# Normalising x by tokens and turning it on TensorE in the opening of an eight-core encoder block

### What does this kernel compute?

```python
mod = (silu(c) @ w_ada + b_ada).reshape(B, 3, 3, 1024)
shift, scale, gate = mod[:, :, 0], mod[:, :, 1], mod[:, :, 2]
h = rms_norm(x, g_norm[0]) * (1 + scale[:, 0]) + shift[:, 0]
x = x + 0.5 * (1 + gate[:, 0]) * swiglu(h, w_ffn1_in, w_ffn1_out)    # 2816 hidden
h = rms_norm(x, g_norm[1]) * (1 + scale[:, 1]) + shift[:, 1]
x = x + (1 + gate[:, 1]) * hybrid_mixer(h, ...)    # chunked attention beside a short convolution
h = rms_norm(x, g_norm[2]) * (1 + scale[:, 2]) + shift[:, 2]
x = x + 0.5 * (1 + gate[:, 2]) * swiglu(h, w_ffn2_in, w_ffn2_out)
x = rms_norm(x, g_final)
```

### What does the change do?

x is loaded as five tiles of 128 tokens by 1,024 channels. ScalarE squares and sums each tile, GpSimd raises to the power, VectorE multiplies the tile by it, TensorE transposes it in eight blocks, and VectorE and ScalarE each copy half out of PSUM into the rows of h. ScalarE then scales and shifts a row in one instruction and makes the high halves in two more. The high halves of the weight blocks stand ahead of the rows, and the order of the first products is another. x by channels is loaded into the same memory later, behind weight chunk 5.

```diff
@@ SyncE
-            for i, (a, b) in enumerate(X_LOADS):
-                sp.dma_start(x[:, a * T:b * T], xw[:, a * T:b * T]).then_inc(x_in[i], 16)
+            for t in range(TT):
+                sp.dma_start(x_tok[:, t * D:(t + 1) * D], xt[t]).then_inc(tok_in[t], 16)
             for t in range(ADA_SLOTS):
                 load_ada(t)
-                if t in (1, 3):
+                if t % 2:
                     load_chunk(t // 2)
-            load_chunk(2)
-            load_chunk(3)
             for t in range(ADA_SLOTS, ADA_START):
                 load_ada(t)
+                if t == ADA_SLOTS + 1:
+                    load_chunk(3)
             for c in range(4, FC + PIECES - MX):
+                if c == 6:
+                    sp.wait_ge(tok_mm, 2 * TT)
+                    for i in range(X_PARTS):
+                        a = slice(i * KD * T // X_PARTS, (i + 1) * KD * T // X_PARTS)
+                        sp.dma_start(x[:, a], xw[:, a]).then_inc(x_in, 16)
@@ GpSimd
-            power(0, 0, TT)
+            for t in range(TT):
+                token_power(t)
@@ ScalarE
+            def token_square(t):
+                act.wait_ge(tok_in[t], 16)
...
+                nc.scalar.activation(tok_junk[t % 2][:], x_tok[:, t * D:(t + 1) * D], ACT.Square, accum_out=ss[:, t:t + 1])\
+                    .then_inc(tok_sq_done, 1)
+            def token_rows(t):
+                act.wait_ge(tok_mm, 2 * t + 2)
+                dst, src = turned_x(t, 1)
+                nc.scalar.copy(dst, src).then_inc(rows_act, 1)
-            def first_high(i):
...
-            def shifted_h(i):
...
+            def first_row(i):
                 k = K_ORDER[i]
                 row = h_f[:, k * T:(k + 1) * T]
+                if i == 0:
+                    act.wait_ge(rows_dve, TT)
+                act.wait_ge(*mod_of(0, SCALE, k))
+                act.wait_ge(*mod_of(0, SHIFT, k))
+                nc.scalar.activation(row, row, ACT.Identity, bias=mcol(0, SHIFT, k), scale=mcol(0, SCALE, k))\
+                    .then_inc(hf_done, 1)
+                act.wait_ge(hf_done, i + 1)
+                for e in range(2):
+                    nc.scalar.copy(h_operand(k, e)[0], hf(k, e)).then_inc(op_hi_done, 1)
...
+            token_square(0)
+            token_square(1)
+            token_square(2)
+            token_rows(0)
+            token_square(3)
+            token_rows(1)
+            token_rows(2)
+            token_square(4)
+            token_rows(3)
             split_hi(0)
             split_hi(1)
...
+            token_rows(4)
+            for i in range(KD):
+                if 1 <= i <= 3:
+                    split_hi(2 * i)
+                    split_hi(2 * i + 1)
+                first_row(i)
             split_hi(8)
             split_hi(9)
@@ VectorE
+            def token_norm(t):
+                dve.wait_ge(tok_pow_done, t + 1)
+                xt_t = x_tok[:, t * D:(t + 1) * D]
+                nc.vector.tensor_scalar(xt_t, xt_t, rinv[:, t:t + 1], None, ALU.mult).then_inc(tok_norm_done, 1)
-            def first_scaled(i):
...
-                nc.vector.scalar_tensor_tensor(h_f[:, k * T:(k + 1) * T], xk(k), mcol(0, SCALE, k), r, ALU.mult, ALU.mult)\
-                    .then_inc(hf_mul, 1)
...
+            dve.wait_ge(crow_mm, 1)
+            nc.vector.tensor_copy(s_row[:], pair[3][:]).then_inc(sc_done, 1)
+            token_var(0)
+            token_norm(0)
+            token_var(1)
+            token_norm(1)
+            token_var(2)
+            token_norm(2)
+            token_rows(0)
+            token_var(3)
+            token_norm(3)
+            token_rows(1)
+            token_rows(2)
+            token_var(4)
+            token_rows(3)
+            token_norm(4)
             linked()
             dve.wait_ge(sc_done, 1)
             ada_sum(0)
+            token_rows(4)
             ada_sum(1)
             split_lo(0)
+            split_lo(1)
             first_low(0)
             ada_sum(2)
             ada_sum(3)
+            for i in range(1, KD):
+                if i < 4:
+                    split_lo(2 * i)
+                    split_lo(2 * i + 1)
+                if i < KD - 1:
+                    ada_sum(2 * i + 2)
+                first_low(i)
+                if i < KD - 1:
+                    ada_sum(2 * i + 3)
...
+                    if p == 0 and m == 0:
+                        dve.wait_ge(x_in, 16 * X_PARTS)
@@ TensorE
             for t in range(TT):
-                mm = nc.tensor.matmul(bank[6][:, t:t + 1], acc[:, t * P:(t + 1) * P], ones[:, 0:1], start=True, stop=True)
-            mm.then_inc(stat_mm, 1)
-            spread_rstd(0, 0, TT, pair[3])
+                pe.wait_ge(tok_norm_done, t + 1)
...
+                for k in range(KD):
+                    mm = nc.tensor.transpose(pair[TURN_PAIR[t]][:, k * P:(k + 1) * P],
+                                             x_tok[:, t * D + k * P:t * D + (k + 1) * P], ident[:])
+                    if k % KH == KH - 1:
+                        mm.then_inc(tok_mm, 1)
...
-            for j0 in (0, 2):
-                for i in range(2):
-                    for j in (j0, j0 + 1):
-                        first_units(i, j)
-            for i in range(2, KD):
+            for i, j in ((0, 0), (1, 0), (0, 1), (1, 1), (2, 0), (2, 1), (0, 2), (1, 2), (2, 2), (3, 0), (3, 1), (3, 2),
+                         (0, 3), (1, 3), (2, 3), (3, 3)):
+                first_units(i, j)
+            for i in range(4, KD):
                 for j in range(4):
-                    mm = first_units(i, j)
...
+                    first_units(i, j)
```

More of the change, by code:

```diff
@@ L166, with build @@
 SM_COLS = 99 + KD
-X_LOADS = ((0, 2), (2, 4), (4, 6), (6, 7), (7, 8))
+X_PARTS = 4
+TURN_PAIR = (0, 1, 2, 0, 3)
 ROW_W, ROW_B, ROW_GA, ROW_GC, ROW_COLS = 0, 3 * DA, 4 * DA, 5 * DA, 6 * DA
-def build(nc, xw, w_ada, small, rows, weights, bias_rows, mask, out):
+def build(nc, xw, xt, w_ada, small, rows, weights, bias_rows, mask, out):
     KB = 1024
@@ L182, in build @@
     x = at("x", KD * T, F32, 0)
+    x_tok = at("x_tok", TT * D, F32, 0)
     R_H = 20 * KB
@@ L206, in build @@
     rstd = at("rstd", T, F32, R_T + 8 * KB)
+    tok_junk = [at(f"tok_junk{i}", D, F32, R_T + 8 * KB + i * 4 * KB) for i in range(2)]
     h_tmp = [at("h_tmp0", T, F32, R_T + 8 * KB + 2560), at("h_tmp1", T, F32, R_T + 5632)]
@@ L302, in build @@
                                                ("small_in", "rows_in", "gf_in", "mask_in", "bias_in"))
-        x_in = [sem(f"x_in{i}") for i in range(len(X_LOADS))]
+        tok_in = [sem(f"tok_in{t}") for t in range(TT)]
+        x_in = sem("x_in")
+        tok_sq_done, tok_var_done, tok_pow_done, tok_norm_done, tok_mm, rows_dve, rows_act = (
+            sem(n) for n in ("tok_sq_done", "tok_var_done", "tok_pow_done", "tok_norm_done", "tok_mm", "rows_dve", "rows_act"))
         raw_in = [sem(f"raw_in{i}") for i in range(RAW)]
@@ L315, in build @@
                                                              ("stat_mm", "var_done", "pow_done", "spread_mm", "rstd_done"))
-        hf_mul, hf_done, op_hi_done, op_ready = (sem(n) for n in ("hf_mul", "hf_done", "op_hi_done", "op_ready"))
+        hf_done, op_hi_done, op_ready = (sem(n) for n in ("hf_done", "op_hi_done", "op_ready"))
         t_pool, t_dve, t_hi_done, t_ready = (sem(n) for n in ("t_pool", "t_dve", "t_hi_done", "t_ready"))
@@ L451, in hf, with turned_x @@
             return h_f[:, a:a + HALF]
+        def turned_x(t, e):
+            src = pair[TURN_PAIR[t]][:, e * BANK:(e + 1) * BANK].rearrange("p (k c) -> p k c", k=KH)
+            dst = h_f[:].rearrange("p (k c) -> p k c", k=KD)[:, e * KH:(e + 1) * KH, t * P:(t + 1) * P]
+            return dst, src
         def window_sums(pair_i):
@@ L531, in power, with token_power @@
                 nc.gpsimd.tensor_tensor(rinv[:, a:b], var[:, a:b], mhalf[:, a:b], ALU.pow).then_inc(pow_done, 1)
+            def token_power(t):
+                pool.wait_ge(tok_var_done, t + 1)
+                nc.gpsimd.tensor_tensor(rinv[:, t:t + 1], var[:, t:t + 1], mhalf[:, 0:1], ALU.pow).then_inc(tok_pow_done, 1)
             def add_square(e, k):
-                pool.wait_ge(sq_done, KD * (1 + e) + k + 1)
+                pool.wait_ge(sq_done, KD * e + k + 1)
                 if k > 1:
-                    pool.wait_ge(acc_done, 7 + 6 * e + k - 1)
+                    pool.wait_ge(acc_done, 6 * e + k - 1)
                 nc.gpsimd.tensor_tensor(acc[:, SCOLS[e]], acc[:, SCOLS[e]], sq[k % 2][:, SCOLS[e]], ALU.add)\
@@ L597, in _ @@
             add_square(1, 1)
-            power(1, *STRETCH[0])
+            power(0, *STRETCH[0])
             for k in range(2, KD - 1):
                 add_square(1, k)
-            power(2, *STRETCH[1])
+            power(1, *STRETCH[1])
             pool.wait_ge(mask_in, 16)
@@ L653, in split_hi @@
                 nc.scalar.copy(block_part(w_hi, n, 0, width(n)), source(n)).then_inc(hi_done, 1)
[L655 to L660, removed]
```

(104 more changed lines are left out.)

### What does the profiler show before the change?

The page is one execution under the profiler, slowest core; times in us unless marked ns, Lnnn a source line. Parts: engine busy times, 40 slices in busy tenths (PEclk is TensorE's granted clock), DMA queues, the critical chain, the costliest instruction groups (busy, mean ns, idle before and its releaser), DMA issues.

```text
span 727.1 us, 10688 instructions; the slowest of 8 cores (723.0 to 727.1 us)
## 1 busy us (share of the span) xinstructions
PE 686.3 (94%) x4086; PEld 640.7 (88%) x4086; DVE 583.7 (80%) x771; ACT 332.2 (46%) x527; POOL 252.8 (35%) x161
## 2 busy tenths in 40 slices
PE   1599989999999999999999999999999998999995
PEld 1589989999999999999999999988888787888884
DVE  4898988899788989889868997586436988877775
ACT  4536512445313542245422443364445357876672
POOL 0006424462334524365124531521037621122232
PEclk9999999999999999999999999999999999888887
DMA  8976436325534444533544437168615469999920
GB/s 248 320 239 182 171 116 201 119 88 197 181 121 143 172 174 145 174 124 137 186 154 146 153 104 244 59 171 282 203 58 170 147 213 336 342 319 342 326 91 29
DMA packets 37345, 133.18 MB, mean 183 GB/s; under 512 B 4369, under 2 KB 4881, under 8 KB 37168
## 3 DMA queue, kind: packets, MB, share of 16 engines
q1 hardware_dynamic: 28944, 102.63, 43.0%
q10 hardware_dynamic: 8064, 29.36, 12.1%
q0 software_dynamic: 288, 0.52, 0.2%
HBM read 131.45 MB, written 0.52 MB: 182 GB/s over the span
## 4 chain that ended last, share of the span: by engine, by line
PE 77%; DVE 13%; issue 4%; DMA 3%; ACT 1%; SPq 1%; POOL 0%; ACTq 0%; POOLq 0%; DVEq 0%
PE pair L1442 73%; DVE w_lo L978 5%; DMA raw<-weights 3%; DVE ada L987 1%; PE pair L1736 1%; DVE op_lo L1153 1%; DVE ada_ring L987 1%; PE pair L1704 1%; DVE h_f L1027 1%; PE pair L1729 1%; SPq L497 1%; ACT w_hi L653 1%; SPq L501 1%; PE pair L1814 1%; DVE op_lo L1034 0%
## 5 line engine op out<-in xcount | busy, mean ns | idle before, releaser
L978 DVE TENSOR_TENSOR w_lo<-raw,w_hi 128x512 fp32r<-128x512 f32 (+1 forms) x200 | 229.6, 1159 | 62.3 <-ACT w_hi L653 60.7
L653 ACT CAST w_hi<-raw 128x512 fp32r<-128x512 f32 (+1 forms) x212 | 171.2, 818 | 157.9 <-PE pair L1442 127.7
L1442 PE MATMUL pair<-op_hi,w_hi 128*128 128x320 f32 x600 | 187.9, 313 | 9.8 <-DVE op_lo L1034 3.5
L1442 PE MATMUL pair<-op_lo,w_hi 128*128 128x320 f32 x600 | 186.5, 311 | 0.0
L1442 PE MATMUL pair<-op_hi,w_lo 128*128 128x320 f32 x600 | 186.5, 311 | 0.0
L1442 PEld LDWEIGHTS pair<-op_hi,w_hi 128*128 128x128 f32 x600 | 113.6, 189 | 13.2 <-DVE b_lo L1034 5.2
L1442 PEld LDWEIGHTS pair<-op_lo,w_hi 128*128 128x128 f32 x600 | 113.7, 189 | 0.0
L1442 PEld LDWEIGHTS pair<-op_hi,w_lo 128*128 128x128 f32 x600 | 113.6, 189 | 0.0
L1442 PE MATMUL pair<-hid_hi,w_hi 128*128 128x320 f32 (+2 forms) x352 | 110.0, 312 | 2.4 <-DVE sil L1109 2.4
L1442 PE MATMUL pair<-hid_hi,w_lo 128*128 128x320 f32 (+2 forms) x352 | 109.3, 311 | 0.0
L1442 PE MATMUL pair<-hid_lo,w_hi 128*128 128x320 f32 (+2 forms) x352 | 109.3, 311 | 0.0
(11 more groups left out here) (185 smaller groups left out, 913.1 us busy)
## 6 DMA issues: line engine op xcount, KB each, us to landing
raw<-weights SPq DMA_DIRECT2D x164, 512.0 KB, 6.9
ada_ring<-w_ada ACTq DMA_DIRECT2D x56, 512.0 KB, 4.1
ada<-w_ada SPq DMA_DIRECT2D x10, 512.0 KB, 7.8
ada_ring<-w_ada SPq DMA_DIRECT2D x6, 512.0 KB, 11.5
bias<-bias_rows SPq DMA_DIRECT2D x8, 320.0 KB, 7.9
x<-xw SPq DMA_DIRECT2D x3, 640.0 KB, 7.8
row<-rows SPq DMA_DIRECT2D x1, 1536.0 KB, 14.8
x<-xw SPq DMA_DIRECT2D x2, 320.0 KB, 10.9
```

The lines of the kernel that those rows point to most:

```text
L653: nc.scalar.copy(block_part(w_hi, n, 0, width(n)), source(n)).then_inc(hi_done, 1)
L978: nc.vector.tensor_tensor(lo, source(n), hi.bitcast(F32), ALU.subtract).then_inc(lo_dve, 1)
L1442: mm = nc.tensor.matmul(dst, a, b, start=first and i == 0, stop=read_between or (last and i == 2), skip_group_check=read_between)
```

### How fast was the old version?

| | |
|---|---|
| time, median of 2 runs | 729.29 us (728.69 to 729.88) |
| the profiled execution: time, span of its slowest core | 729.12 us, 727.1 us |
| TensorE matmuls, busy | 686.3 us (94%) |
| VectorE, busy | 583.7 us (80%) |
| ScalarE, busy | 332.2 us (46%) |
| GpSimd, busy | 252.8 us (35%) |
| chain that ended last: TensorE, VectorE, DMA | 77%, 13%, 3% |
| 0 to 20 us: TensorE, VectorE, ScalarE busy; DMA share | 4.23, 7.75, 8.81 us; 0.89 |
| 20 to 40 us: the same | 12.86, 18.64, 8.35 us; 0.93 |
| 40 to 60 us: the same | 19.04, 18.92, 8.95 us; 0.64 |

### Did it help?

The edit saved 0.83% of the run time.

The changed kernel is faster by 0.8%: its ratio to the kernel before is 0.9917 (95% interval 0.9902 to 0.9932), about 723.2 us against 729.29, 6 us won where 1.3 were forecast and the range ended at 724.5. A second set of executions gave 0.9908 (0.9885 to 0.9932). In some executions of either kernel the cores of one die run at a lower clock and the time is longer; they are left out of every ratio here. The profile is from the second set: 723.85 us, span 721.9 us.

The account below looks back on a forecast made before the run. Opening bound by loads, then VectorE, from about 36 us TensorE. The first four units ending 1 to 1.5 us later, against a gate wait cut from 2.4 to about 0.3 us, gave about 1 us won: 728.0 us, between 724.5 and 731.5.

Parts of the forecast that it names:

- the later start that was set against it: Opening: first product at 27 to 28 us, second row about 33 us, some 2 us later than before.
- The load of x: Start of the opening: x loads have the same bytes, so the last tile still lands near 15 us.
- The first failed step: Opening, rows one and two of h: first product at 27 to 28 us, second row about 33 us, some 2 us later.
- The second failed step: Opening: the 6.1 us scaling of h taken from VectorE lies mostly in the stretch TensorE already fills.
- "Nearly all": First four units: TensorE's waits come to 7.5 us, nearly all for the first two rows of h.
- TensorE runs the remaining products of the first four blocks through: After the second row: TensorE runs the remaining 31 units at 0.88 us, ending the four units near 63 us.
- loss of 1 to 1.5 us: End of the first four units: TensorE finishes near 63 us, 1 to 1.5 us later than before.
- The 2.4 us wait: First gate product: VectorE ends its rows about 5 us sooner, so this wait shrinks to about 0.3 us.
- The faster pace of TensorE sooner: Opening: the transposes may bring TensorE to its faster pace sooner, worth up to 2 us.
- The 2 us charged for the slow pace: Remaining 31 units of the first four: about 2 us added for products at TensorE's slow pace.
- The second load of x: Later load of x, 2.6 MB: falls where the queues have room and is needed much later.

### Why was the prediction wrong?

It forecast 728.0 us, a gain of about 1 us; the change won 6. The direction was right, in part by luck: the gain was to come from a shorter wait that stood elsewhere and gave nothing clear, and the later start that was set against it did not come. The size was wrong.

The main cause of the gain is that VectorE no longer multiplies the rows of h by their scale, about 0.8 us a row. With this alone put back on VectorE and everything else of the change in place, the kernel took 728.6 us, ratio 0.9985 to the kernel before, against 0.9908 for the changed kernel beside it: 5.6 of its 6.7 us were lost. Normalising x in tiles of tokens wins at most the other 1.1 us by itself; what it does is make the scaling of a row a matter of two columns, scale and shift, which ScalarE does in one instruction of 0.92 us.

Two steps failed: when the first two rows would be ready, and that the scaling of the others was hidden.

- **The load of x.** The last tile was forecast to land near 15 us. Its square started at 14.2 to 16.3 us over the cores, 15.2 in the mean, so that term held.
- **The first failed step: rows one and two ready at 27 to 28 and 33 us, "some 2 us later than before".** The products of these rows started at 23.65 and 29.4 us in the mean of the cores, 0.5 and 1.2 us earlier than before. Between a landing near 15 us and a product at 27 to 28 us lay 12 to 13 us. The steps listed (square, power, multiplication, transposes, copies, and the row with its casts) made 7.6 of them; the other 4.4 to 5.4 us were given to engines waiting for each other, and this term was too large. From the start of the last square to the first product every core took only 8.3 to 8.6 us, steps and waits together. On core 0 the power took 0.55 us instead of 1, the multiplication 0.75 instead of 0.9, the row and its casts about 1.8 instead of 2.0, and the waits came to about 2 us. The transposes are not the reason: forecast at 1.9 us, they took 1.09 us on core 0 and 1.97 and 1.91 us on cores 4 and 7, where the whole stretch took 8.4 and 8.3 us all the same. Which of the waits was over-estimated stays open: the forecast gives them as one lump, and no run isolated one. The distance from the first row to the second, 5.8 us, was as worked out.
- **The second failed step: the scaling "lies mostly in the stretch that TensorE already fills".** With rows three to eight alone scaled on VectorE the kernel took 726.09 us (ratio 0.9959), 3.7 us more than the changed kernel by the ratios. TensorE looked full before, 19.04 of the 20 us from 40 to 60, because busy time counts the whole 0.3 us of each product, while products that follow without a wait start 0.147 us apart and overlap. It had 49 products from 44 to 52 us where 57 fit. VectorE's rows were 4.2 us apart, TensorE needed 3.5 us for one, and the end of the first four blocks of output hung on VectorE's last row. In the changed kernel that row is ready 4.3 us before TensorE is through.
- **"Nearly all" of the 7.5 us of waits in the first four blocks was put down to the first two rows.** The two starts account for 2.76 and 3.09 us of it on core 0, 5.9 together; the rest was already waiting for low parts of weights and of later rows.
- **TensorE runs the remaining products of the first four blocks through, once the second row is there.** Right for the changed kernel: no wait between 28.5 and 58.1 us on core 0, and with VectorE held for 1.9 us ahead of the second row the first product on the hidden activations came 2.0 us later. The blocks ended at 58.1 us there, not near 63, by about as much as the second row was early. And an end near 63 us would have been no loss of 1 to 1.5 us: before, they ended at about 63.4 us, as TensorE had waited for rows.
- **The 2.4 us wait that would shrink to 0.3 us at the end of the opening.** The place was misread: before, that wait stood at 100 us, and the one behind the first four blocks was 0.6 us. At 100 us it did shrink, to 0.9 us, but a wait of 1.1 to 2.6 us for the next low parts took its place.
- **The faster pace of TensorE sooner, worth up to 2 us.** The transposes did bring the faster pace, but it was gone before the first product: on core 0 the granted clock was half again from about 19.4 us, and on every core the first six products ran at the slow pace. The last product at the slow pace started at 34.5 us before and 34.0 us in the changed kernel, mean of the cores, less of a gain than the second row's 1.2 us. The 2 us charged for the slow pace held: 15 to 21 products behind the second row started 0.267 us apart instead of 0.147, an estimated 1.8 to 2.5 us.
- **The second load of x.** On core 0 the queues were full (DMA share 1.00 from 36 to 52 us, 0.77 before), and TensorE waited for nothing in that time. It was not taken away in a run.

4.0 us of the 6 are passed at the first product on the hidden activations (91.6 us before, 87.6 us after, mean of the cores). With the first two rows scaled on VectorE 1.6 us of that went, with the other six 2.9 us. About 1.2 us more were won by the start of the mixer (476.2 to 471.0 us), and with all rows scaled on VectorE this part stayed, so something else in the change brings it. Shorter waits near 100 us are seen on some cores in the traces; no run isolated them. The two executions that were traced differ by 5.3 us (729.12 and 723.85 us), of which 5.2 are passed at the mixer; the rest of the 6 us was not located.

### What carries over to other kernels?

When one engine makes rows for another, compare how far apart the rows come with the time that the other needs for one; if the maker is slower, as VectorE was here with 4.2 us against 3.5, an instruction taken from it can count even where the user shows 95% busy. Count the instructions in a stretch beside its busy time. And before a wait from a total enters a sum, look up in the timeline where it stands.

### What did the runs show of the hardware?

On core 0 eight transposes of 128x128 took 1.94 us at the start of either kernel and 1.09 us for each of the last two tiles of the changed one, after TensorE had been turning tiles nearly without a break from 9.25 to 13.7 us. On cores 4 and 7 the last eight took 1.97 and 1.91 us again: TensorE had waited 2.2 and 2.1 us for that tile, and the granted clock from 18 to 19 us was 0.50 and 0.53. The windows of core 0 of the changed kernel (busy us, matmuls, granted clock, DMA share, GB/s) show the clock come and go:

```profile
10.00:15.00 5.00, 4.17 (x26) 1.00 0.98 319
15.00:20.00 5.00, 1.73 (x14) 0.94 1.05 325
20.00:25.00 5.00, 1.97 (x6) 0.50 0.97 297
25.00:30.00 5.00, 1.51 (x6) 0.50 1.02 373
30.00:35.00 5.00, 5.00 (x26) 0.69 0.99 337
35.00:40.00 5.00, 5.00 (x36) 1.00 1.00 318
```

1.00 is 2.4 GHz and 0.50 is 1.2 GHz. (The column does not show every slow stretch: in the kernel before it reads 1.00 on core 0 from 25 to 36 us, while products start 0.267 us apart.) With TensorE mostly waiting from 18.3 to 28.5 us it fell to the lower level, and it rose again while the products of the second row ran. The Trainium skill, "TensorE: Matmul & The Clock Gate", section "What's actually happening", says that "the default state is throttled, and activity releases the throttle"; the trace agrees, with products 0.267 us apart behind the waiting and 0.147 us apart from 33.15 us on. It also shows that on core 0 the activity spent on the transposes bought nothing for the products 4.4 us of waiting later.
